# Another order for the first loads of a hybrid decoder block on eight cores

**Trace summary.** How to read it: one execution, slowest core, us unless ns; L and a number is a source line. 1 busy time by engine, 2 the same in 40 slices (tenths; PEclk the granted TensorE clock), 3 DMA queues, 4 the chain that set the end, 5 groups by cost and what they waited for, 6 DMA issues and landing times.

```text
span 1631.8 us, 23913 instructions; the slowest of 8 cores (1611.4 to 1631.8 us)
## 1 busy us (share of the span) xinstructions
PE 1431.5 (88%) x8390; PEld 668.0 (41%) x8390; DVE 861.4 (53%) x1216; ACT 596.8 (37%) x951; POOL 245.6 (15%) x169
## 2 busy tenths in 40 slices
PE   1888999888884779999996889998999999999974
PEld 0344444444543433434342434443444444444431
DVE  5145436888878735739481433534533333344536
ACT  1555545666665523132322334453211111111233
POOL 1244436363335210000000010000000000000000
PEclk9999999999997888889998999999999999999997
DMA  9611212120105968221266547002231312121014
GB/s 169 164 42 49 78 52 78 33 66 14 40 14 104 174 158 129 85 72 46 85 119 153 103 78 154 1 0 40 39 52 26 53 27 39 20 39 20 1 52 155
DMA packets 84643, 115.27 MB, mean 71 GB/s; under 512 B 7728, under 2 KB 54832, under 8 KB 82736
## 3 DMA queue, kind: packets, MB, share of 16 engines
q0 software_dynamic: 46816, 41.45, 18.1%
q1 hardware_dynamic: 37712, 72.29, 14.2%
HBM read 129.49 MB, written 25.69 MB: 95 GB/s over the span
## 4 chain that ended last, share of the span: by engine, by line
PE 67%; DVE 11%; ACT 8%; issue 8%; DMA 4%; SPq 1%; DVEq 0%; POOL 0%; ACTq 0%; POOLq 0%
PE PS L71 66%; ACT L77 2%; DVE sb_R L86 2%; DVE sb_RA L89 2%; DMA xr_s<-sb_xp 2%; DVE sb_RX L80 2%; DMA sb_RA<-xT_prev 1%; ACT sb_RK L77 1%; DVE sb_Sst L80 1%; DVE sb_RA L86 1%; ACT sb_R L77 1%; DVE sb_t L80 1%; DMA sb_flag<-flag 1%; ACT sb_RB L77 1%; SPq L95 1%
## 5 line engine op out<-in xcount | busy, mean ns | idle before, releaser
L71 PE MATMUL PS<-sb_R 128*128 128x512 bf16 (+2 forms) x2096 | 445.0, 366 | 33.2 <-DVE sb_R L86 17.6
L71 PEld LDWEIGHTS PS<-sb_R 128*128 128x128 bf16 x2096 | 187.7, 101 | 262.1 <-issue 102.4
L77 ACT ACTIVATE sb_sg<-PS 128x512 bf16<-128x512 f32 x88 | 52.5, 597 | 367.5 <-PE PS L71 364.4
L80 DVE TENSOR_TENSOR sb_aT<-PS,sb_sg 128x512 bf16<-128x512 f32 x88 | 60.8, 691 | 237.4 <-PE PS L71 231.2
L71 PE MATMUL PS<-sb_aT,sb_R 128*128 128x512 bf16 x704 | 163.0, 389 | 14.2 <-DVE sb_R L80 7.1
L71 PE MATMUL PS<-sb_RA 128*128 128x512 bf16 x592 | 146.5, 384 | 21.5 <-ACT sb_xbcT L77 8.3
L71 PE MATMUL PS<-sb_R,sb_Wob 128*128 128x512 bf16 x512 | 126.0, 403 | 7.0 <-ACT sb_R L77 5.8
L71 PEld LDWEIGHTS PS<-sb_aT,sb_R 128*128 128x128 bf16 x704 | 69.9, 100 | 102.2 <-issue 27.8
L71 PE MATMUL PS<-sb_R,sb_RA 128*128 128x512 bf16 x480 | 106.5, 379 | 1.0 <-DVE sb_R L86 0.9
L77 ACT ACT_TABLE_LOAD x69 | 88.5, 1283 | 41.1 <-DMA sb_flag<-flag 23.3
L80 POOL TENSOR_TENSOR sb_xw<-sb_xdt,sb_ex 128x1024 bf16<-128x1024 bf16 x31 | 68.2, 2201 | 193.0 <-DVE sb_xdt L80 193.0
(11 more groups left out here) (155 smaller groups left out, 1802.7 us busy)
## 6 DMA issues: line engine op xcount, KB each, us to landing
sb_RA<-xT_own SPq DMA_DIRECT2D x10, 1024.0 KB, 7.3
sb_RA<-xT_prev SPq DMA_DIRECT2D x8, 1024.0 KB, 7.3
sb_xp<-xT_own SPq DMA_DIRECT2D x24, 256.0 KB, 3.2
xr_s<-sb_xp SPq DMA_DIRECT2D x24, 256.0 KB, 3.3
hT_s<-sb_R SPq DMA_DIRECT2D x5, 1024.0 KB, 11.0
yT_s<-sb_ynT SPq DMA_DIRECT2D x16, 256.0 KB, 2.4
sb_R<-hT_s SPq DMA_DIRECT2D x4, 1024.0 KB, 9.0
sb_R<-w_in POOLq DMA_DIRECT2D x8, 512.0 KB, 25.9
```

Of the source, the lines that this page charges most:

```text
L71: return Quiet() if self.e is None else self.e.matmul(out=out, lhsT=lhsT, rhs=rhs, start=start, stop=stop)
L77: return Quiet() if self.e is None else self.e.activation(**kw)
L80: return Quiet() if self.e is None else self.e.tensor_tensor(**kw)
```

**Timings so far.**

| | before |
|---|---|
| time, median of 3 runs | 1636.24 us (1630.16 to 1793.31) |
| the profiled execution: time, span of its slowest core | 1633.56 us, 1631.8 us |
| spans of the eight cores | 1611.4 to 1631.8 us |
| TensorE matmul busy, share of the span | 1431.5 us, 88% |
| VectorE, ScalarE, GpSimd busy | 861.4, 596.8, 245.6 us |
| DMA packets | 115.27 MB, mean 71 GB/s |
| weights and other casting loads (q0) | 41.45 MB, 18.1% of 16 engines' span |
| other loads and stores (q1) | 72.29 MB, 14.2% |

**Reference program.**

```python
h = rmsnorm(x, norm_mix_g[i])
proj = h @ w_in[i]
z, xbc, dt_raw, glu = jnp.split(proj, [Z_END, XBC_END, DT_END], axis=-1)

xbc = jax.nn.silu(causal_depthwise_conv(xbc, ssd_conv_w[i], ssd_conv_b[i]))
xs, Bm, Cm = jnp.split(xbc, [SSD_WIDTH, SSD_WIDTH + SSD_GROUPS * SSD_STATE], axis=-1)
dt = jax.nn.softplus(dt_raw.astype(jnp.float32) + ssd_dt_bias[i].astype(jnp.float32))
A = -jnp.exp(ssd_A_log[i].astype(jnp.float32))
...
y = ssd_chunked(xh, dt, A,
                Bm.reshape(Bsz, S, SSD_GROUPS, SSD_STATE),
                Cm.reshape(Bsz, S, SSD_GROUPS, SSD_STATE))
y = y + ssd_D[i].astype(jnp.float32)[:, None] * xh.astype(jnp.float32)
y = y.reshape(Bsz, S, SSD_WIDTH) * jax.nn.silu(z.astype(jnp.float32))
...
x = x + jnp.concatenate([y, u], axis=-1) @ w_out[i]
```

**Patch.** The ten loads of constants go out from ScalarE's queue, at its start, and not from SyncE's behind x of tile 0; ScalarE's first activation, which reads a constant, moves behind its squares of tile 0. GpSimd issues the weights only once x of tile 0 has landed. The fourth piece of the xBC weights is cut from 384 to 128 columns; the 256 C columns cut off (chunks 10 and 11, first wanted in tile 3) and the 1024 z columns are issued once x of tile 1 has landed. SyncE issues x of tile 1 only once the third piece of the weights has landed. On TensorE a chunk of the projection waits for the eight pieces of hT one by one, and chunks 10 and 11 wait for the load of z.

```diff
--- before.py
+++ after.py
@@ -531,10 +531,10 @@
         def inproj(t, c):
             b = dr.next("inp", t, c)
             lo = 480 if tail_only(t, c) else 0
-            pe.wait_ge(*l_wx[c // 3].at())
-            pe.wait_ge(*s_hT.at(t, 7))
+            pe.wait_ge(*(l_wx[c // 3].at() if c < 10 else l_wz.at("z")))
             pe.wait_ge(*banks.take(b, s_pre, t, c))
             for kc in range(8):
+                pe.wait_ge(*s_hT.at(t, kc))
                 ins = pe.matmul(pb(b)[:, lo:512], Wa[:, kc, 1024 + c * 128:1024 + (c + 1) * 128], hT[t % 2][:, kc, lo:512], kc == 0, kc == 7)
             ins.then_inc(*s_inp.inc(t, c))
 
@@ -549,7 +549,7 @@
 
         def zproj(t, st, h):
             b = dr.next("z", t, st, h)
-            pe.wait_ge(*l_wz.at())
+            pe.wait_ge(*l_wz.at("z"))
             pe.wait_ge(*banks.take(b, s_sz, t, st, h))
             for kc in range(8):
                 ins = pe.matmul(pb(b), hT[t % 2][:, kc, st * 128:(st + 1) * 128], Wa[:, kc, h * 512:(h + 1) * 512], kc == 0, kc == 7)
@@ -958,9 +958,16 @@
 
 
     def act_ssd(act):
-        act.wait_ge(*s_const.at())
-        act.wait_ge(*s_init.at(0))
-        act.activation(out=nA[:], in_=sm[:, 16:32], func=AF.Exp).then_inc(*s_nAe.inc())
+        act.dma_start(out=sm[:], in_=sm_d).then_inc(*s_const.dma(0))
+        act.dma_start(out=cw[:], in_=cw_d).then_inc(*s_const.dma(1))
+        act.dma_start(out=cb[:], in_=cb_d).then_inc(*s_const.dma(2))
+        act.dma_start(out=ident[:], in_=ident_d).then_inc(*s_const.dma(3))
+        act.dma_start(out=cst[:], in_=cst_d).then_inc(*s_const.dma(4))
+        act.dma_start(out=gcol[:], in_=gcol_d).then_inc(*s_const.dma(5))
+        act.dma_start(out=dcol[:], in_=dcol_d).then_inc(*s_const.dma(6))
+        act.dma_start(out=fv[:], in_=fv_d).then_inc(*s_const.dma(8))
+        act.dma_start(out=gain1[:], in_=gbc_d).then_inc(*s_const.dma(9))
+        act.dma_start(out=flag[:], in_=flag_d).then_inc(*s_const.dma())
 
         def norm_rstd(t):
             if t:
@@ -1062,6 +1069,9 @@
             act.wait_ge(*l_x[h].at(0))
             for c in range(4 * h, 4 * h + 4):
                 act.activation(out=hT[0][:, c, :], in_=xt[:, c, :], func=AF.Square).then_inc(*s_sq0.inc(c))
+        act.wait_ge(*s_const.at())
+        act.wait_ge(*s_init.at(0))
+        act.activation(out=nA[:], in_=sm[:, 16:32], func=AF.Exp).then_inc(*s_nAe.inc())
         norm_rstd(0)
         for g in STEPS:
             t, st = g // 4 + 1, g % 4
@@ -1603,11 +1613,16 @@
 
 
     def pool_ssd(pool):
+
+        pool.wait_ge(*l_x[1].at(0))
         for q in range(4):
-            pool.dma_start(out=Wa[:, :, 1024 + 384 * q:1024 + 384 * (q + 1)], in_=w_in_v[:, :, 1024 + 384 * q:1024 + 384 * (q + 1)]).then_inc(*l_wx[q].dma())
+            n = 384 if q < 3 else 128
+            pool.dma_start(out=Wa[:, :, 1024 + 384 * q:1024 + 384 * q + n], in_=w_in_v[:, :, 1024 + 384 * q:1024 + 384 * q + n]).then_inc(*l_wx[q].dma())
             if q == 0:
                 pool.dma_start(out=Wa[:, :, 2560:2576], in_=w_in_v[:, :, 2560:2576]).then_inc(*l_wdt.dma())
-        pool.dma_start(out=Wa[:, :, 0:1024], in_=w_in_v[:, :, 0:1024]).then_inc(*l_wz.dma())
+        pool.wait_ge(*l_x[1].at(1))
+        pool.dma_start(out=Wa[:, :, 2304:2560], in_=w_in_v[:, :, 2304:2560]).then_inc(*l_wz.dma("C"))
+        pool.dma_start(out=Wa[:, :, 0:1024], in_=w_in_v[:, :, 0:1024]).then_inc(*l_wz.dma("z"))
 
         def squares(t):
             if t >= 2:
@@ -1710,16 +1725,8 @@
 
         load_x(0, 0)
         load_x(0, 1)
-        sp.dma_start(out=sm[:], in_=sm_d).then_inc(*s_const.dma(0))
-        sp.dma_start(out=cw[:], in_=cw_d).then_inc(*s_const.dma(1))
-        sp.dma_start(out=cb[:], in_=cb_d).then_inc(*s_const.dma(2))
-        sp.dma_start(out=ident[:], in_=ident_d).then_inc(*s_const.dma(3))
-        sp.dma_start(out=cst[:], in_=cst_d).then_inc(*s_const.dma(4))
-        sp.dma_start(out=gcol[:], in_=gcol_d).then_inc(*s_const.dma(5))
-        sp.dma_start(out=dcol[:], in_=dcol_d).then_inc(*s_const.dma(6))
-        sp.dma_start(out=fv[:], in_=fv_d).then_inc(*s_const.dma(8))
-        sp.dma_start(out=gain1[:], in_=gbc_d).then_inc(*s_const.dma(9))
-        sp.dma_start(out=flag[:], in_=flag_d).then_inc(*s_const.dma())
+
+        sp.wait_ge(*l_wx[2].at())
         load_x(1, 0)
         load_x(1, 1)
         sp.dma_start(out=memx, in_=memT_v).then_inc(*l_memx.dma("raw"))
```

**Predicted.** DMA was taken to bound the kernel before the input projection's first matmuls, TensorE behind that point. The sum of tile 1 at 48 us in place of 64 gains 16 us: from 1636 us (1633.6 profiled) to 1619, range 1607 to 1631.

**Effect.** Faster: a run takes 1.2% less time than it did.

| | before | changed |
|---|---|---|
| first chip, median of 14 runs each | 1635.56 us | 1611.44 us |
| second chip, median (9 and 5 runs) | 1622.09 us | 1606.88 us |
| ratio, first chip | | 0.9877, 95% interval 0.9854 to 0.99 |
| ratio, second chip | | 0.991, 95% interval 0.9895 to 0.9924 |
| profiled execution on the first chip, spans of the cores | 1611.4 to 1631.8 us | 1592.0 to 1605.7 us |

The account below looks back on a forecast made before the run.

Parts of the forecast that it names:

- Step 1: Start of the kernel: x of tile 0 and constants land near 14 us, so the norm starts near 23 us, not 32.00.
- Step 2: Input projection, tile 0: x of tile 1 lands by 44 us, squares take 4 us, sum stands at 48 us, not 64.
- Step 3: Behind the sum of tile 1: TensorE sets the pace; waits by piece counted only at the start, TensorE starting near 24 us.
- Step 4: Tile 2: its x, issued beside the z weights, comes late and the wait only moves there; 1645 us, chance of slower 0.02.

**Why the prediction was right in its total and wrong in its split.**

The prediction was 1619 us (range 1607 to 1631) with a gain of 16 us, all of it from the loads at the start. The kernel took 1611.4 us, and on a chip where the kernel before takes 1622.1 us it gained 15.2. The direction, the small size and the place of the first gain were right. That the 16 us came out so closely is luck: the loads brought half of them, and a gain that the forecast did not have brought the other half.

**The main cause is a pair of equal parts.** The other order of the first loads, alone, took the kernel from 1622.0 to 1616.3 us; the waits by piece, alone, from 1622.0 to 1616.1 us. In the start times of the same VectorE instruction they brought 8.0 and 7.7 us by 330 us (median of the eight cores), and both together 15 to 16.5 us.

**Step 1: weights share the DMA engines with x and the constants, and taking them out brings the start forward. Right.** VectorE started behind the constants at 16.6 us, not 23.3. With the constants loaded from SyncE's queue as before and the weights still held back, it started at 15.7 us: holding back the weights brought it, not ScalarE's queue.

**Step 2: TensorE's wait for the sum of tile 1 ends at 48 us, not 64. Mis-sized: it ended at 59.5 us on that core.** Three terms were too small, and the first two make up the difference:

- x of tile 1 was forecast to land at 44 us and landed at 49.1 on core 4. The weights were forecast to start at 12 us; they wait for all of x of tile 0 and left at 15.5, since the constants, issued beside that x from ScalarE's queue, shared the DMA engines with it: with the constants behind it in SyncE's queue the weights left at 12.7 us. They then took 21.7 us to the third piece and not 20. That is 5.1 us. Over the eight cores the landing was at 42.0 to 49.0 us with a median of 44.9, so this term was right for the middle of the cores and missed for the slowest.
- The squares behind the landing were forecast at 4 us and took 10.3, on every core. The prediction read the 4.04 us of the kernel before, which are those of the second half; the first half had been squared while the second was on its way. The new code has GpSimd wait for the second half in order to issue the C and z weights, and the squares stand behind that wait: 2.2 us of issuing and 8.0 us of squares for both halves. That is 6.3 us, and it is the main error of this step. With the two loads moved behind the squares the kernel took 1601.7 us beside 1606.9 for the change on the same chip.
- TensorE's six chunks of tile 0 were forecast from 24 us for 20 us, done by 44. They ran from 26.2 to 49.7 us on core 4 and ended at 48.8 to 50.4 us over the cores. With the waits by piece the first chunk starts earlier but runs at the pace of the norm: with the load order alone the six chunks went from 29.8 to 50.5 us (mean of the cores), with both from 25.4 to 49.5, so a start 4.4 us earlier ended 1.0 us earlier. Here the squares came later still and hid it, but the forecast 48 us was out of reach: even with the loads behind the squares no core had its last square before 49.8 us.

The first two together are 11.4 us: 48 became 59.4. Over the eight cores the load order brought 7 to 8 us at this point, where 16 had been forecast.

**Step 3: behind that point TensorE sets the pace, and the waits by piece matter for the start only. Wrong.** The projection waits for the norm in every tile, and in tiles 2 to 4 TensorE had nothing else ready. The waits by piece, alone, cut its waits for the norm between 100 and 240 us from 9.8 us in three waits of some 3.3 us each to 3.9 us in twelve short ones, with the matmuls of seven pieces running in between. The kernel gained nothing at tile 1 and 7 us by 220 us. Part of it may be the clock: from 70 to 240 us the mean granted clock of the cores was 0.94 to 0.96 in the kernel before and with the load order alone, and 0.97 to 0.99 with the waits by piece, alone or in the whole change (1.0 is 2.4 GHz, and the dips are stretches at 1.2). On core 4, the 20 us from 160 on, which hold the second of the three waits, had 0.75 in the kernel before; in the changed kernel none from 80 to 240 us had less than 0.91. The Trainium skill ("TensorE: Matmul & The Clock Gate", "Part 1: The HAM clock gate") has the engine's clock gated to half after idle time, and the trace agrees in that most of the dips went with the waits. The 0.03 of 170 us would be some 5 us of work at full clock, an estimate for a TensorE that is never idle; how the 7 us divide between overlap and clock was not measured. The trace of the kernel before shows this wait of 3.25 us at 118.6 us; the prediction rested on rows from the first 66 us only.

**Step 4: x of tile 2 beside the z weights could come late and undo the gain (1645 us). It did not.** On core 4 it landed at 76.2 us, where it had been 79.5, and the 7 us that the load order alone brought at tile 1 were still there at 220 us (8.3).

**What is left open.** The parts sum to 14.1 us of the mean span and the change has 17.1. Where the other 3 us come from was not shown; they do not arise in the first 330 us, where the parts add up, and single runs of the changed kernel differ by up to 3.6 us in the mean span. What moving the constants to ScalarE's queue cost in the end was not measured on one chip either: with them back in SyncE's queue the first norm of tile 1 came 2 to 3 us earlier still, and one run took 1604.7 us. On the first chip the kernel before took 13 us longer than on the second, and two of its cores showed a granted clock of 0.82 from 600 to 760 us. Why is open. The changed kernel shows such a pair there in 5 of 12 executions, and the times of the kernel before suggest one in nearly each; no run tells whether the change has a part in that. The ratio 0.9877 therefore holds more than the gain at the start.

**What to carry to other kernels.**

When one wait in an engine's fixed order is moved ahead of work that does not need it, that work moves too: count everything behind a new wait, not only the transfer it guards. A wait for the last piece of a tile costs again in each tile where the consumer has nothing else ready, so its gain is read over all tiles and not at the place where the change seems to act. If loads compete, holding back the large one that is not needed yet is what helps. Another queue for the small ones brought them in no earlier here, and as they then ran beside the load that the next step waits for, that one landed some 2.6 us later.

**What the runs showed of the hardware that was not expected.**

In the changed kernel the casting loads of the weights moved 103 to 196 GB/s (counted as written in bf16) when they had the DMA engines nearly to themselves, from 19 to 36 us, and the plain loads of x of tile 1 reached 222 to 377 GB/s in the slices from 40 to 49 us. Putting the loads one behind the other hardly changed the engines' time for the weights (59.6% of 16 engines over 70 us for 5.27 MB, where it was 57.4% for 5.28 MB), but each hand-over costs a hole: between x of tile 0 and the weights three slices of 1.75 us moved 49, 2 and 32 GB/s, and between the weights and x of tile 1 two moved 19 and 60.
